# Two attentions and an output projection, re-staged in the second block of a two-block network

**Profile.** The page is one execution under the profiler, slowest core; times in us unless marked ns, Lnnn a source line. Parts: engine busy times, 40 slices in busy tenths (PEclk is TensorE's granted clock), DMA queues, the critical chain, the costliest instruction groups (busy, mean ns, idle before and its releaser), DMA issues.

```text
span 3461.8 us, 49439 instructions
## 1 busy us (share of the span) xinstructions
PE 3306.4 (96%) x20586; PEld 2949.8 (85%) x20586; DVE 2147.7 (62%) x2962; ACT 1445.3 (42%) x1846; POOL 181.1 (5%) x268
## 2 busy tenths in 40 slices
PE   7999999999999999999999898999969999999998
PEld 7988887778789999999999678886647999999786
DVE  6778767766656565555665556565465666666444
ACT  5433444445433333333333355442344444444343
POOL 1100000111000000000000000000000000000000
PEclk9999999999999999999999899999989999999999
DMA  7777765777767777776777466654216566666765
GB/s 272 250 239 248 225 182 177 242 265 235 224 188 238 216 216 222 219 225 210 217 225 218 153 199 190 173 155 115 80 43 206 155 183 184 184 184 183 227 193 158
DMA packets 412673, 685.29 MB, mean 198 GB/s; under 512 B 29424, under 2 KB 192240, under 8 KB 411680
## 3 DMA queue, kind: packets, MB, share of 16 engines
q1 hardware_dynamic: 377216, 551.90, 51.7%
q0 software_dynamic: 35232, 130.22, 12.3%
HBM read 671.52 MB, written 10.50 MB: 197 GB/s over the span
## 4 chain that ended last, share of the span: by engine, by line
PE 89%; DVE 5%; ACT 3%; issue 1%; DMA 1%; POOL 0%; ACTq 0%; DVEq 0%; POOLq 0%
PE lin L531 15%; PE lin L533 14%; PE lin L532 14%; PE lin L522 13%; PE lin L523 12%; PE lin L524 12%; DVE wlo L1433 1%; PE psS L689 1%; ACT whi L916 1%; PE psS L667 1%; PE psS L484 1%; PE psM L553 1%; PE psT L678 1%; PE psS L773 1%; PE psS L602 0%
## 5 line engine op out<-in xcount | busy, mean ns | idle before, releaser
L1433 DVE TENSOR_TENSOR wlo<-raw,whi 128x1024 fp32r<-128x1024 f32 (+2 forms) x1056 | 1279.5, 1213 | 1117.2 <-ACT whi L916 1114.5
L916 ACT ACTIVATE whi<-raw 128x1024 fp32r<-128x1024 f32 (+2 forms) x1056 | 1107.4, 1050 | 1574.3 <-PE lin L533 924.6
L522 PE MATMUL lin<-h2hi,whi 128*128 128x256 f32 x1408 | 399.7, 284 | 3.1 <-DVE h2lo L1454 3.1
L523 PE MATMUL lin<-h2lo,whi 128*128 128x256 f32 x1408 | 399.0, 283 | 0.0
L524 PE MATMUL lin<-h2hi,wlo 128*128 128x256 f32 x1408 | 399.0, 283 | 0.0
L522 PEld LDWEIGHTS lin<-h2hi,whi 128*128 128x128 f32 x1408 | 271.0, 192 | 3.5 <-DVE h2lo L1454 3.5
L523 PEld LDWEIGHTS lin<-h2lo,whi 128*128 128x128 f32 x1408 | 271.0, 192 | 0.0
L524 PEld LDWEIGHTS lin<-h2hi,wlo 128*128 128x128 f32 x1408 | 270.9, 192 | 0.0
L1522 DVE SCALAR_TENSOR_TENSOR acc_x<-raw_ada,csil,acc_x 128x512 f32<-128x512 f32 x360 | 268.2, 745 | 0.0
L522 PE MATMUL lin<-hbhi,whi 128*128 128x256 f32 x896 | 259.9, 290 | 3.0 <-DVE hklo L1465 3.0
L531 PE MATMUL lin<-whi,hahi 128*128 128x512 f32 x640 | 257.2, 402 | 4.6 <-DVE halo L1461 4.1
(11 more groups left out here) (463 smaller groups left out, 6674.1 us busy)
## 6 DMA issues: line engine op xcount, KB each, us to landing
raw_ada<-in_w_ada POOLq DMA_DIRECT2D x192, 512.0 KB, 5.1
raw<-in_w_kv SPq DMA_DIRECT2D x384, 256.0 KB, 3.1
raw<-in_w_up SPq DMA_DIRECT2D x176, 512.0 KB, 3.7
raw<-in_w_in_a SPq DMA_DIRECT2D x128, 512.0 KB, 4.2
raw<-in_w_in_b SPq DMA_DIRECT2D x96, 512.0 KB, 4.4
raw<-in_w_in SPq DMA_DIRECT2D x88, 512.0 KB, 3.8
raw<-in_w_down SPq DMA_DIRECT2D x88, 512.0 KB, 4.2
raw<-in_w_mem_kv SPq DMA_DIRECT2D x64, 512.0 KB, 4.7
```

The costliest lines, as they stand in the source:

```text
L522: nc.tensor.matmul(out, wh, xhi[:, k, :], start=begins, stop=False)
L523: nc.tensor.matmul(out, wh, xlo[:, k, :], start=False, stop=False)
L916: return nc.scalar.activation(out, in_, ACT.Copy)
L1433: nc.vector.tensor_tensor(wlo[:, j, 0:n], raw[:, u % RAW_SLOTS, 0:n], whi[:, j, 0:n].bitcast(F32), ALU.subtract).then_inc(*split.mark(u))
```

**Old kernel.**

| what | value |
|---|---|
| time, median of 3 runs | 3460.55 us (3457.47 to 3461.33) |
| profiled execution: time, span | 3463.13 us, 3461.8 us |
| TensorE matmul busy | 3306.4 us (96% of the span) |
| VectorE busy | 2147.7 us (62%) |
| ScalarE busy | 1445.3 us (42%) |
| chain that ended last | TensorE 89%, VectorE 5%, ScalarE 3%, issue 1% |
| DMA | 685.29 MB, mean 198 GB/s |

**Computes.**

```python
h  = modulate(rmsnorm(x, norm1_w), sh1, s1)
hc = modulate(rmsnorm(ctx, norm1_w), sh1c, s1c)
# for h and for hc (hc needs keys and values only):
p = h @ w_in
q_da, k_da, v_da = p[:, :1024], p[:, 1024:2048], p[:, 2048:3072]        # 8 heads of 128
c_q, c_kv, k_rope = rmsnorm(p[:, 3072:3456]), rmsnorm(p[:, 3456:3712]), p[:, 3712:3776]
q_mla = c_q @ w_uq            # 8 heads of 128 + 64
k_mla, v_mla = c_kv @ w_ukv   # 8 heads of 128 and 128
# rotary embedding on q_da, k_da, k_rope and the last 64 of q_mla, for h only

# differential attention, per head and block of 128 queries
w = softmax(q1 @ k1.T * s) - lam * softmax(q2 @ k2.T * s)
o_da = rmsnorm(w @ v_da, subln_w) * (1 - lambda_init)
# latent attention, per head and block of 128 queries
o_mla = softmax(q_mla @ k_mla.T * s2) @ v_mla

x  = x + g1 * (concat(o_da, o_mla) @ w_o)
h2 = modulate(rmsnorm(x, norm2_w), sh2, s2)
x  = x + g2 * (conv_ffn(h2))
```

**Patch.** The input projection of the own tokens is reordered and cut by halves of the heads. `x_tail`, which holds the latents, comes before the context's `ctx_ukv`. Of the queries only heads 0 to 3 (`x_q0`) come before the latent up-projections `x_uq` and `x_ukv`; then `x_k0`, `x_v0`, `x_q1`, `x_k1` and `x_v1`, each one block of eight units. The normalizations of the two latents share one reciprocal root.

The latent attention becomes four chains, each with a PSUM bank, a probability tile and a transposed tile of its own; `abreast` advances two of them per step. When they end, their output is transposed (`mix_l`). Then the two query blocks of the differential attention run abreast, three steps apart, each with two banks that hold scores, transposed weights and output in turn; the next head's scores now wait until this head's output has left its bank. All of it is one line of side work, one step a unit, beside `x_k0` to `x_v1` and `out_l`.

The output projection is split by rows: `out_l` takes the 1024 rows of the latent heads and puts its result into `x3`; `out_d` takes the other 1024 after the differential attention, and VectorE adds the parts, the gate and the residual. The diff, cut to its core (ScalarE's and the DMA queues' programs follow the same order):

```diff
         ("ctx_kv", t["w_in_2"][0], KD, blocks_of(1024, 2048)),
+        ("x_tail", t["w_in_2"][0], KD, [[(3072, 512)], [(3584, 192)]]),
         ("ctx_ukv", t["w_ukv_2"][0], KR // P, ukv),
-        ("x_tail", t["w_in_2"][0], KD, [[(3072, 512)], [(3584, 192)]]),
-        ("x_q", t["w_in_2"][0], KD, blocks_of(0, 1024)),
+        ("x_q0", t["w_in_2"][0], KD, blocks_of(0, BLK)),
         ("x_uq", t["w_uq_2"][0], QR // P, uq),
         ("x_ukv", t["w_ukv_2"][0], KR // P, ukv),
-        ("x_kv", t["w_in_2"][0], KD, blocks_of(1024, 2048)),
-        ("out_2", t["w_o_2"][0], KD, blocks_of(0, D)),
+        ("x_k0", t["w_in_2"][0], KD, blocks_of(1024, BLK)),
+        ("x_v0", t["w_in_2"][0], KD, blocks_of(2048, BLK)),
+        ("x_q1", t["w_in_2"][0], KD, blocks_of(BLK, BLK)),
+        ("x_k1", t["w_in_2"][0], KD, blocks_of(1024 + BLK, BLK)),
+        ("x_v1", t["w_in_2"][0], KD, blocks_of(2048 + BLK, BLK)),
+        ("out_l", t["w_o_2"][0][AH * P:], LH, blocks_of(0, D)),
+        ("out_d", t["w_o_2"][0][:AH * P], AH, blocks_of(0, D)),
         ("up", t["w_up_2"][0], KD, [[(f * BLK + h * FF, BLK)] for f in range(FF // BLK) for h in range(2)]),
         ("down", t["w_down_2"][0], KF, blocks_of(0, D)),
...
-        mix_c = at("mix_c", 122, [P, NT, D])
-        pl, pTl = at("pl", 118, [P, 2 * S]), at("pTl", 120, [P, 2 * S])
-        subln = at("subln", 74, [P, P])
-        p1 = [at(f"p1_{tt}", kb_, [P, 2 * S]) for tt, kb_ in enumerate((58, 66))]
-        p2 = [at(f"p2_{tt}", kb_ + 2, [P, 2 * S]) for tt, kb_ in enumerate((58, 66))]
-        wT = [at(f"wT_{tt}", kb_ + 4, [P, 2 * S]) for tt, kb_ in enumerate((58, 66))]
-        da_junk = [at(f"djunk{tt}", kb_ + 6, [P, P], BF16) for tt, kb_ in enumerate((58, 66))]
-        da_scores = [[lin_bank[tt][0][:, :], lin_bank[tt][1][:, :]] for tt in range(NT)]
-        da_bank = [psM[:, :], psS[:, 1, :]]
-
-
-        mchi, mclo = at("mchi", 58, [P, KD, S], F32R), at("mclo", 74, [P, KD, S], F32R)
-        x3, x2_res = at("x3", 90, [P, NT, D]), at("x2_res", 106, [P, NT, D])
-        g1 = at("g1", 138, [P, D])
+        pl = [at(f"pl{i}", kb_, [P, 2 * S]) for i, kb_ in enumerate((118, 122, 126, 16))]
+        pTl = [at(f"pTl{i}", kb_ + 2, [P, 2 * S]) for i, kb_ in enumerate((118, 122, 126, 16))]
+        mla_bank = [psS[:, 0, :], psS[:, 1, :], psT[:, :], psM[:, :]]
+        mix_l, mix_d = at("mix_l", 130, [P, NT, LH * P]), at("mix_d", 118, [P, NT, AH * P])
+        subln = at("subln", 20, [P, P])
+        p1 = [at(f"p1_{tt}", kb_, [P, 2 * S]) for tt, kb_ in enumerate((106, 112))]
+        p2 = [at(f"p2_{tt}", kb_ + 2, [P, 2 * S]) for tt, kb_ in enumerate((106, 112))]
+        wT = [at(f"wT_{tt}", kb_ + 4, [P, 2 * S]) for tt, kb_ in enumerate((106, 112))]
+        da_junk = [at(f"djunk{tt}", kb_, [P, P], BF16) for tt, kb_ in enumerate((20.5, 20.75))]
+        da_scores = [[psS[:, 0, :], psS[:, 1, :]], [psT[:, :], psM[:, :]]]
+
+
+        mlhi, mllo = at("mlhi", 178, [P, LH, S], F32R), at("mllo", 186, [P, LH, S], F32R)
+        mdhi, mdlo = at("mdhi", 58, [P, AH, S], F32R), at("mdlo", 66, [P, AH, S], F32R)
+        x3, x2_res = at("x3", 138, [P, NT, D]), at("x2_res", 74, [P, NT, D])
+        g1 = at("g1", 126, [P, D])
...
+        def abreast(lane, parts, at_once):
+
+            lines = [[part] for part in parts]
+            while any(lines):
+                for first in range(0, len(lines), at_once):
+                    for line in lines[first:first + at_once]:
+                        yield from lane.advance(line)
+                    yield PAUSE
...
+            elif name == "mix_l":
+                for tt in range(NT):
+                    for h in (LH - 2, LH - 1):
+                        yield from pe.wait_ge(mla_d, (h, tt, "out"))
+            elif name == "mix_d":
+                yield from pe.wait_ge(da_d, (c + 1, 1, "scaled"))
...
-        def pe_latent():
-            for h in range(LH):
+        def pe_latent(i):
+            bank, tt = mla_bank[i], i % 2
+            q = slice(tt * P, (tt + 1) * P)
+            yield from pe.wait_ge(hi, ("kr_x", 0))
+            yield from pe.wait_ge(lo, ("cq", 1))
+            yield from pe.wait_ge(lo, ("ck", 0))
+            yield from pe.wait_ge(ada_d, ("sum", ADA_BLOCKS - 1))
+            for h in range(i // 2, LH, 2):
                 half = slice((h % 2) * ROPE, (h % 2 + 1) * ROPE)
                 yield from pe.wait_ge(taken_a, ("x_uq", h // 2))
                 for job in ("ctx_ukv", "x_ukv"):
-                    yield from pe.wait_ge(taken_a, (job, 3))
-                    yield from pe.wait_ge(taken_d, (job, 3))
-                yield from pe.wait_ge(hi, ("kr_x", 0))
-                for tt in range(NT):
-                    q = slice(tt * P, (tt + 1) * P)
-                    if (h, tt) != (0, 0):
-                        yield from pe.wait_ge(mla_d, (h, 0, "out") if tt else (h - 1, 1, "out"))
-                    else:
-                        yield from pe.wait_ge(lo, ("ck", 0))
-                    nc.tensor.matmul(psS[:, 0, :], qnT[:, h, q], knT[:, h, :], start=True, stop=False)
-                    nc.tensor.matmul(psS[:, 0, :], qrT[half, h // 2, q], krT[half, :], start=False, stop=True).then_inc(
-                        *mla_p.mark((h, tt, "scores")))
-                    yield PAUSE
-                    yield PAUSE
-                    yield from pe.wait_ge(mla_a, (h, tt, "exp"))
-                    for c in range(4):
-                        ins = nc.tensor.transpose(psT[:, c * P:(c + 1) * P], pl[:, c * P:(c + 1) * P], ident[:, :])
-                    ins.then_inc(*mla_p.mark((h, tt, "turned")))
-                    yield PAUSE
-                    yield PAUSE
-                    yield from pe.wait_ge(mla_d, (h, tt, "turned"))
-                    for c in range(4):
-                        ins = nc.tensor.matmul(psS[:, 0, 0:P], pTl[:, c * P:(c + 1) * P], vml[:, c, h * P:(h + 1) * P],
-                                               start=(c == 0), stop=(c == 3))
-                    ins.then_inc(*mla_p.mark((h, tt, "out")))
-                    yield PAUSE
+                    yield from pe.wait_ge(taken_a, (job, h // 2))
+                    yield from pe.wait_ge(taken_d, (job, h // 2))
+                if h >= 2:
+                    yield from pe.wait_ge(mla_d, (h - 2, tt, "out"))
+                nc.tensor.matmul(bank, qnT[:, h, q], knT[:, h, :], start=True, stop=False)
+                nc.tensor.matmul(bank, qrT[half, h // 2, q], krT[half, :], start=False, stop=True).then_inc(*mla_p.mark((h, tt, "scores")))
+                yield PAUSE
+                yield from pe.wait_ge(mla_a, (h, tt, "exp"))
+                for c in range(4):
+                    ins = nc.tensor.transpose(bank[:, c * P:(c + 1) * P], pl[i][:, c * P:(c + 1) * P], ident[:, :])
+                ins.then_inc(*mla_p.mark((h, tt, "turned")))
+                yield PAUSE
+                yield from pe.wait_ge(mla_d, (h, tt, "turned"))
+                for c in range(4):
+                    ins = nc.tensor.matmul(bank[:, 0:P], pTl[i][:, c * P:(c + 1) * P], vml[:, c, h * P:(h + 1) * P], start=(c == 0), stop=(c == 3))
+                ins.then_inc(*mla_p.mark((h, tt, "out")))
+                yield PAUSE
+
+        def pe_mix_l():
+            for n in range(pairs_of("mix_l")):
+                yield from pe_turn("mix_l", n)
+                yield PAUSE
         def pe_differential(tt):
             q = slice(tt * P, (tt + 1) * P)
-            bank = da_bank[tt]
-
-            def scores(h):
+            first, second = da_scores[tt]
+            if tt:
+                yield from pauses(3)
+            for n in range(pairs_of("mix_l")):
+                yield from pe.wait_ge(lo, ("mix_l", n))
+            for h in range(AH):
+                for job in (f"x_q{h // 4}", f"x_k{h // 4}"):
+                    yield from pe.wait_ge(taken_a, (job, 0))
+                    yield from pe.wait_ge(taken_d, (job, 0))
                 if h:
-                    for i in range(2):
-                        yield from pe.wait_ge(da_a, (tt, h - 1, "exp", i))
+                    yield from pe.wait_ge(da_a, (tt, h - 1, "turned"))
+                    yield from pe.wait_ge(da_d, (tt, h - 1, "out"))
                 for i in range(2):
                     nc.tensor.matmul(da_scores[tt][i], qdaT[i * HALF:(i + 1) * HALF, h, q], kdaT[i * HALF:(i + 1) * HALF, h, :],
                                      start=True, stop=True).then_inc(*da_p.mark((tt, h, "scores", i)))
-
-            yield from scores(0)
-            for h in range(AH):
                 yield from pauses(3)
-                if h + 1 < AH:
-                    yield from scores(h + 1)
-                yield PAUSE
                 yield from pe.wait_ge(da_d, (tt, h, "weights"))
-                if h:
-                    yield from pe.wait_ge(da_d, (tt, h - 1, "out"))
                 for c in range(4):
-                    ins = nc.tensor.transpose(bank[:, c * P:(c + 1) * P], p1[tt][:, c * P:(c + 1) * P], ident[:, :])
```

(249 more changed lines are left out.)

162 lines of the change are left out of this document (65 added, 97 removed).

**After the run.** New time over old: 0.9939, so faster.

The changed kernel takes 3441.56 us (median of 4 runs, 3436.7 to 3444.37) against 3460.94 us for the kernel before (4 runs, 3457.47 to 3464.13): 19.4 us less, ratio 0.9939 with a 95% interval of 0.9924 to 0.9954. (The ratios here are those on record; they differ by up to 0.0007 from the quotients of the medians.) The profiled execution took 3441.08 us, with a span of 3439.8 us against 3461.8.

The account below looks back on a forecast made before the run. TensorE and one attention's chain of waits were taken to bound in turn. Stretches of 257 us become 80 + 54 + 30 + 37 + 10 = 211, 46 less; 10 given back leaves 36 less: 3425 us, range 3402 to 3450.

Parts of the forecast that it names:

- The rival, latent attention in four chains: Beside x_kv: the gain is latent attention no longer waiting or spilling out, all of it, about 3441 us; no chance given.
- That attention beside linears is paid at TensorE's own time only, and that mixed units hardly wait: Mixed stretch: hardly any TensorE work added; a piece beside linears costs 3.4 us, against 9.4 to 10.3 a bare head.
- The feared way to slower: Mixed steps: TensorE works in order; 1.5 us softmax wait in each of 56 returns 84 us, about 3500; slower 0.07.
- 73 steps against 56 units, 17 left bare, 37 us: x_k0 to out_l: 73 attention steps, 56 units; about 17 steps, 3.4 heads, drain bare at some 11 us a head.
- A tail of 10 us stays: From the last differential product's end (2578.1) to out_2 (2588), 10 us remain.
- A linear unit costs 2.5 us: Priced from out_2: 32 units keep TensorE busy for all of 79.0 us, so 80 us for x_kv's 32 units.
- the sum: Attention stretches: 80 for 32 units, 54 latent pieces, 30 differential pieces, 37 bare, 10 tail: 211 us instead of 257.
- 84 for the attention's own work: Beside linears: about 54 us for 16 latent pieces plus 30 for 4.6 differential heads, two pieces each.
- 46 us less in the stretches with attention: Two stretches with attention, with the tail, take 211 us instead of 257, 46 us less.
- the 257 that was read: Before the change: 152.0 us with x_kv and most latent attention, then 105.0 us of attention with no linear beside.
- 10 us for all side costs: Given back: waits inside mixed units, shorter cover of the latents by x_q0 alone, VectorE's additions in out_d; 36 less remains.

**Why the direction was right and the gain half of the forecast.**

**Main cause of the measured outcome.** The change puts most of the differential attention beside linear layers, and the layer that makes the difference is `out_l`, the half of the output projection that needs the latent heads only. With the remaining attention drained ahead of `out_l` instead of put between its units, and all else of the change kept, the kernel took 3459.66 us, a ratio of 0.9995 (0.9985 to 1.0004) to the kernel before: of the 19.4 us nothing clear of noise was left. In the traces that edit lengthens attention alone from 40.3 to 75.5 us and shortens `out_l` from 60.3 us (with attention in it) to 44.3. A step is the piece of attention put between two units of a layer. With eight more steps put beside units (two a unit in `x_k0`), bare attention fell from 40.3 to 20.6 us, the mixed stretch grew from 240.0 to 250.1, and the time was 3429.16 us, ratio 0.9911.

What is gained per step has two parts. One is the wait for VectorE and ScalarE, which TensorE fills with layer work. The other is the clock: beside layers the granted clock was 1.00, in bare attention 0.78, and most groups of the same matmuls take longer there. Two of them after the change, beside layers and then bare (line, result<-operands, shapes, count; busy us, mean ns of one; idle us before):

```profile
L820 PE MATMUL psT<-kdaT,qdaT 64*128 64x512 f32 x10 | 5.6, 641 | 0.0
L825 PE MATMUL psS<-ident,p 128*128 128x128 f32 x20 | 3.0, 274 | 1.3 <-DVE p L2015 1.3
```

```profile
L820 PE MATMUL psT<-kdaT,qdaT 64*128 64x512 f32 x6 | 5.3, 980 | 0.0
L825 PE MATMUL psS<-ident,p 128*128 128x128 f32 x12 | 3.2, 426 | 0.0
```

By TensorE's busy time, whose ends are modelled, the second part is not small: 9.8 of the 22.0 us between the two profiled executions, and 4.6 of the 9.6 us that the eight steps gave; the rest was idle time. No run separates the two.

**The rival, latent attention in four chains,** is real but not what decides. Alone in the kernel before it gave 3451.09 us, ratio 0.9970. The change without `out_l`'s cover contains it and was no faster than before, so the rest of the change then gave about 8.6 us back (3459.66 against 3451.09). One place of that is seen in the traces, whose spans differ by 6.6 us: the projection in two layers takes 44.3 + 9.8 + 51.2 = 105.3 us with its tail where `out_2` with its tail takes 101.2. A bare head of the differential attention is slower without the scores that ran ahead (11.2 us against 9.4 to 10.3), but the stretches with attention, beside layers and bare together and less the eight units of `x_q1` (22.2 us), are nearly equal in the two: 179.7 + 75.5 - 22.2 = 233.0 us against 144.0 + 87.7 = 231.7. How the remainder splits between the halved queries and keys and the new order of inputs was not run alone.

**The steps of the forecast, one by one.** It forecast 3425 us, 36 less than before; the time was 3441.56 us.

- *That attention beside linears is paid at TensorE's own time only, and that mixed units hardly wait.* Right: TensorE was idle for 2.0 of 240.0 us there. The feared way to slower, 1.5 us of waiting in each mixed step, did not come at one step a unit. It appears at two steps a unit in `out_l`, with 13.0 us idle in 86.0.
- *73 steps against 56 units, 17 left bare, 37 us.* Near: 40.3 us. *A tail of 10 us stays.* Right: 10.1 us.
- *A linear unit costs 2.5 us.* This is the step that failed. It was read from a stretch of 79 us (2588 to 2667 us) that was taken for all of `out_2`; `out_2` runs on to 2679.6 us, 91.6 us for 32 units, 2.86 us each, and 2.77 us each where `out_l` ran alone (44.3 us for 16). At a granted clock of 1.00 a unit's twelve matmuls start 0.23 us apart, 2.7 us in all. The mixed stretch, less the 24 units that the sum left with other layers (eight of `x_q1` and 16 of `out_l`, 66.5 us at 2.77), took 240.0 - 66.5 = 173.5 us where the sum had 164: 80 for 32 units and 84 for the attention's own work. The 32 units of `x_kv`'s work are 32 x 0.27 = 8.6 us of these 9.5. That the rest, 84.9 us, comes so near 84 is luck, for its errors cancel: a differential piece costs about 2.4 us at the full clock and not 3.3 (about 8 us too many for 9.2 pieces), while the rotary transpositions, the turning of the latent output, the 2.0 us of idle time and the slow first matmul after scores were not in the sum.
- *46 us less in the stretches with attention.* Measured: 148.3 + 96.6 + 9.9 = 254.8 us before against 173.5 + 40.3 + 10.1 = 223.9, so 30.9 us less. Of the 15.1 us that are missing, 9.5 are those above, 3.3 those by which the attention left bare was longer than its 37, and 2.2 those by which the stretches before were shorter than the 257 that was read.
- *10 us for all side costs.* About half of it came: the projection costs 44.3 + 51.1 = 95.4 us instead of 91.6, 3.8 us more, and the inputs 112.5 + 22.2 (eight units) = 134.7 instead of 133.0, 1.7 us more. That leaves 30.9 - 3.8 - 1.7 = 25.4 us. The two profiled executions differ by 22.0: the one after is 2.7 us slower ahead of everything that was changed, and 0.7 behind it. The medians differ by 19.4 us.

So the mechanism held, with the clock as a part of it that the forecast did not price apart, and its size did not: the price of the layer work that covers was 10% too low, because a stretch was cut off before its layer ended.

**What to carry to other kernels.**

A softmax chain that runs alone costs its whole latency, and beside independent matmuls little more than its matmuls: here 2.5 us a step against 1.3. Part of the difference is the clock (0.78 granted alone, 1.00 beside a layer), so compare TensorE's busy time and not only its idle time. Look for the part of the next layer that is already computable (here the rows of the output projection for the heads that are done), and count steps against units to see what will stay bare; but each chain needs its latency in units too, and at two steps a unit in `out_l` the waits were back, 13.0 us of 86.0. When a layer is priced from a trace, find its first and last instruction first: a bound set by eye made every unit 10% too cheap.

**What the runs showed of the hardware.**

After the tail, TensorE starts `out_d` at the lower of its two clock levels. The timeline of `out_d`'s first matmuls after the change:

```profile
2605.76 0.79 PE L549 MATMUL lin<-whi,mdhi 128*128 128x512 f32 x1 [1.67 <-DVE mdlo L1489]
...
2606.78 0.63 PE L551 MATMUL lin<-whi,mdlo 128*128 128x512 f32 x1
2607.20 0.63 PE L549 MATMUL lin<-whi,mdhi 128*128 128x512 f32 x1
...
2612.63 0.40 PE L549 MATMUL lin<-whi,mdhi 128*128 128x512 f32 x1
2612.86 0.39 PE L550 MATMUL lin<-wlo,mdhi 128*128 128x512 f32 x1
```

From start to start it is 0.42 us in the first unit and 0.23 us in the next. In the 10.1 us before, TensorE had been busy for 3.2 us and the granted clock was 0.50, that is 1.2 GHz, and 1.00 is 2.4 GHz. The first unit so costs about 12 x 0.2 = 2.4 us more than another. The page "TensorE: Matmul & The Clock Gate" of the Trainium skill, section "Wait — 56ns, not 53.3ns?", gives 426.7 ns cold and 215.7 ns warm for back-to-back matmuls of 512 columns; the trace agrees for the lower level, and lies about 6% over the page at the higher one, in matmuls that each change their weights.

Inside the mixed stretch, at a granted clock of 1.00, a linear matmul that follows a score matmul of attention takes longer too. From the chain of waits after the change (start, duration, what):

```profile
2351.51 1.05 PE psS L787 x2
2352.56 0.43 PE lin L549
2352.99 0.23 PE lin L550
2353.22 0.24 PE lin L551
```

The first costs 0.43 us against 0.23 for the next. The forecast had not priced this switch; 16 such cases lie on the chain in the mixed stretch, all behind scores of 64 rows, 3.2 us together. Ends of matmuls are modelled; by their starts the timeline has 0.34 us (2352.49 to 2352.83) against 0.23, which would make 1.8 us of it. What it is made of was not tried.
